# Another engine issues the per-layer row stores, and one gate part moves ahead of a norm

### What does this kernel compute?

```python
h = rmsnorm(x, g_mix)
z = h @ w_in                       # latents, rope key, window q/k/v, and two gates of 1024 columns
q_m = (rmsnorm(c_q) @ w_uq)        # 8 latent-attention heads of 96
kv_m = (rmsnorm(c_kv) @ w_ukv)     # 8 heads of 64 + 64
q_m, k_m = rope(rmsnorm(q_m)), rope(rmsnorm(k_m))
q_w, k_w = rope(rmsnorm(q_s)), rope(rmsnorm(k_s))      # window attention heads
merged = sigmoid(a_mla + b) * (o_m @ w_br_mla) + sigmoid(a_swa + b) * (o_w @ w_br_swa)
x = x + merged @ w_out
x = x + moe(rmsnorm(x))            # 64 experts, top 8, and a shared expert
x = x + sigmoid(rmsnorm(x) @ w_ple_gate + b_ple) * (p @ w_ple_proj)
```

### What was edited?

The four stores of the per-layer rows, with their waits, leave ScalarE's program. SyncE issues them now, behind all of its early loads, on its own DMA queue. In VectorE's program the lower part of the fourth gate block is made ahead of the fourth tile's head norms. Nothing else differs.

```diff
@@ block.sync @@
             sp.dma_start(wuq, w_uq[0].rearrange("(k p) d -> p k d", p=P)).then_inc(d_wu, 16)
             sp.dma_start(wukv, w_ukv[0].rearrange("(k p) d -> p k d", p=P)).then_inc(d_wu, 16)
+            for t in range(NT):
+                sp.wait_ge(a_pp, t + 1)
+                sp.wait_ge(v_pp, t + 1)
+                sp.dma_start(pp_rows[tsl(t)], pp_st[:, t]).then_inc(d_pps, 16)
             for g in range(KD):
@@ block.scalar @@
             def pp_out(t):
                 act.wait_ge(pe_pp, t + 1)
                 act.activation(pp_st[:, t, 0:BANK], bank[2 * (t % 2)][:], ACT.Copy).then_inc(a_pp, 1)
-                act.wait_ge(a_pp, t + 1)
-                act.wait_ge(v_pp, t + 1)
-                act.dma_start(pp_rows[tsl(t)], pp_st[:, t]).then_inc(d_pps, 16)
@@ block.vector @@
-            gate_lower(2); head_norms(3); gate_lower(3)
+            gate_lower(2); gate_lower(3); head_norms(3)
```

### What did one profiled run look like?

One profiled execution on the slowest core, in us unless ns is written; L12 is line 12 of the kernel. 1 busy time (PEld: TensorE's weight loads), 2 busy tenths in 40 slices (PEclk: granted clock), 3 DMA queues, 4 the chain that ended last, 5 costly groups with the idle time before them and its releaser, 6 DMA issues.

```text
span 1246.6 us, 17302 instructions
## 1 busy us (share of the span) xinstructions
PE 1178.9 (95%) x5690; PEld 826.3 (66%) x5690; DVE 876.1 (70%) x1288; ACT 685.3 (55%) x1065; POOL 291.8 (23%) x281
## 2 busy tenths in 40 slices
PE   6899899999999999999999999999999999999098
PEld 3786678777764586466666666666666766666076
DVE  3523772455544435788899989998999899886885
ACT  4322433444433011266888788877887788786321
POOL 2012494000000004133322332232223222321010
PEclk9899999999999999999999999999999999999599
DMA  8402132500012017568999999999999999996781
GB/s 317 163 1 66 35 100 70 203 1 2 1 50 86 34 61 313 216 221 310 380 387 387 382 383 384 391 384 385 388 385 372 372 383 388 378 367 229 313 322 51
DMA packets 57101, 301.17 MB, mean 242 GB/s; under 512 B 10309, under 2 KB 22361, under 8 KB 38490
## 3 DMA queue, kind: packets, MB, share of 16 engines
q1 hardware_dynamic: 40802, 263.77, 55.5%
q0 software_dynamic: 14336, 33.58, 7.7%
q10 hardware_dynamic: 1912, 3.15, 0.7%
HBM read 285.78 MB, written 31.46 MB: 254 GB/s over the span
## 4 chain that ended last, share of the span: by engine, by line
PE 89%; DVE 5%; ACT 2%; issue 1%; POOL 1%; DMA 1%; SPq 0%; ACTq 0%; DVEq 0%; POOLq 0%
PE bank L1844 14%; PE bank L1817 9%; PE bank L1818 8%; PE bank L1819 8%; PE bank L1550 5%; PE bank L1704 5%; PE bank L1821 4%; PE bank L1926 4%; PE bank L1675 4%; PE bank L1728 4%; PE bank L1801 3%; PE bank L1753 2%; PE bank L1645 2%; PE bank L1601 2%; PE bank L1650 2%; PE bank L1596 2%
## 5 line engine op out<-in xcount | busy, mean ns | idle before, releaser
L1351 DVE TENSOR_TENSOR gu_lo<-arena,gu_hi 128x2048 fp32r<-128x2048 f32 (+1 forms) x128 | 258.7, 2021 | 53.5 <-ACT gu_hi L889 53.4
L889 ACT ACTIVATE gu_hi<-arena 128x1024 fp32r<-128x1024 f32 (+1 forms) x192 | 226.5, 1203 | 26.1 <-PE bank L1753 14.1
L666 POOL DMA_INDIRECT y_rows<-arena,idx x64 | 112.2, 1754 | 417.6 <-ACT arena L920 410.3
L1817 PE MATMUL bank<-gu_hi,xT_hi 128*96 128x512 f32 x448 | 180.8, 404 | 0.0
L1818 PE MATMUL bank<-gu_lo,xT_hi 128*96 128x512 f32 x448 | 178.1, 398 | 0.0
L1819 PE MATMUL bank<-gu_hi,xT_lo 128*96 128x512 f32 x448 | 177.4, 396 | 0.0
L1357 DVE TENSOR_TENSOR w_lo<-arena,w_hi 128x2048 fp32r<-128x2048 f32 x64 | 146.3, 2286 | 2.8 <-ACT w_hi L896 2.8
L896 ACT ACTIVATE w_hi<-arena 128x2048 fp32r<-128x2048 f32 x64 | 122.2, 1910 | 0.0
L544 POOL TENSOR_SCALAR rtmp<-ssum 128x1 f32<-128x1 f32 x20 | 7.7, 386 | 391.5 <-ACT arena L863 272.0
L1819 PEld LDWEIGHTS bank<-gu_hi,xT_lo 128*96 128x96 f32 x448 | 72.9, 163 | 31.4
L1817 PEld LDWEIGHTS bank<-gu_hi,xT_hi 128*96 128x96 f32 x448 | 73.1, 163 | 27.8
(11 more groups left out here) (305 smaller groups left out, 2174.5 us busy)
## 6 DMA issues: line engine op xcount, KB each, us to landing
arena<-in_w_exp_gu SPq DMA_DIRECT2D x64, 2048.0 KB, 8.2
arena<-in_w_exp_down SPq DMA_DIRECT2D x64, 1024.0 KB, 8.6
arena<-y_rows SPq DMA_DIRECT2D x16, 1024.0 KB, 7.3
arena<-in_w_in SPq DMA_DIRECT2D x8, 1024.0 KB, 5.3
arena<-in_w_in SPq DMA_DIRECT2D x6, 960.0 KB, 20.0
arena<-in_x SPq DMA_DIRECT2D x8, 512.0 KB, 7.8
arena<-in_w_out SPq DMA_DIRECT2D x1, 4096.0 KB, 13.0
arena<-in_w_ple_gate SPq DMA_DIRECT2D x1, 4096.0 KB, 16.0
```

The source lines that it names most:

```text
L666: pool.indirect_dma_start(y_rows, bass.IndirectOffsetOnAxis(idx[:, i.s8, 1:2], 0), y_sb[0:SLOTS, i.s2], None, bounds_check=last_y, oob_is_ ...
L889: act.activation(gu_hi[h][:, k0 - base:k1 - base], w_gu[i.s4][:, k0:k1], ACT.Copy).then_inc(a_guhi, 1)
L1351: dve.tensor_tensor(gu_lo[i.s4][piece], w_gu[i.s4][:, k0:k1], gu_hi[piece].bitcast(f32), ALU.subtract).then_inc(v_gulo, 1)
L1817: mm(out_gu, xT_hi[:, k], upper, start=k == 0, stop=False)
```

### How fast was the old version?

| what | value |
|---|---|
| median of 3 runs | 1249.93 us |
| the profiled execution's own time | 1248.56 us |
| its span in the profile | 1246.6 us |
| TensorE (PE) busy | 1178.9 us, 95% |
| VectorE (DVE) busy | 876.1 us, 70% |
| ScalarE (ACT) busy | 685.3 us, 55% |
| GpSimd (POOL) busy | 291.8 us, 23% |
| share of TensorE in the chain that ended last | 89% |
| mean granted clock of TensorE | 0.977 |

### What was expected?

TensorE was taken to set the end nearly throughout this stretch, leaving only its waits and slow clock to win: 4.8 + 2.0 + 3.4 = 10.2 us, 1249.9 to 1239.7; predicted 1239.8 us, range 1236.5 to 1244.0.

### Did it help?

Faster: a run takes 0.67% less time than it did.

The changed kernel takes 1241.24 us, the median of 4 runs (1238.67 to 1242.49), beside 1249.76 for the kernel before: ratio 0.9933, 95% interval 0.992 to 0.9945. That is 8.5 us faster, where 10.2 was forecast. Measured once more, later, the same pair gave 1242.79 and 1250.02: ratio 0.9947, interval 0.9935 to 0.996, or 7.2 us.

What follows compares the result with a forecast made beforehand.

Steps and rivals of the forecast that it cites:

- An earlier start of the projection: Input projection on TensorE: without the store ScalarE rounds the weight half earlier, so it starts near 30.1 us; 4.8 us gained.
- the named danger: Start of the projection: the second weight half lands only just before 29 us, so the first part gains nothing.
- The clock kept at full: Start of the projection: with about 1.5 us idle instead of 6.18, TensorE's clock does not fall; 2.0 us gained.
- The gate blocks: Gate projections: 5.5 us gained at the fourth gate, about 2.1 given back before the seventh; net 3.4 us.
- Everything later moves forward as it is: All stages after the gate projections: they shift earlier unchanged, so the 10.2 us sum reaches the end.
- their reader at 98 us: Stores of the per-layer rows: they land far ahead of their reader at 98 us.
- The strongest way to end slower: Late second weight half, and a seventh-gate wait whose clock drop costs more than the second part saves: 1252 us; slower 0.02.

### Why was the prediction right in its main step and too high in its sum?

**The main cause.** Nearly all of the gain is the earlier start of the input projection. TensorE could not start the input projection until all four per-layer tiles were copied out of PSUM, and VectorE's part of that was held up by ScalarE, which stood waiting for VectorE's copy before it could issue a store. Taking the wait away starts the projection at 30.2 us instead of 34.9, and its first 4 us run at full clock instead of half. With the stores moved alone the kernel took 1241.8 us beside 1249.66 (ratio 0.9935, interval 0.9918 to 0.9952); with both parts of the change it took 1241.24 beside 1249.76 (0.9933). Which engine issues them did not matter here: with the stores left on ScalarE but further back in its program the projection started at 30.1 and the kernel took 1242.75.

**An earlier start of the projection, 4.8 us forecast.** Measured 4.7 (34.93 to 30.22). The chain was forecast step by step, the weight half at about 24.2, its lower part at 26, the last copy ending at 30.1; the trace has 24.33, 26.16 and 30.1. The weight half had landed by then, so the named danger, that it might not, was not met.

**The clock kept at full, 2.0 us forecast.** Right: the gate blocks start 6.5 us earlier, 4.7 of it the start, so the clock gave 1.8. That the gap itself caused the slow stretch is shown: with 25 extra matmuls of no use filling it in the kernel before, the projection started at the same 34.93 us, ran at 1.00 instead of 0.50, and the gate blocks came 1.8 us earlier.

**The gate blocks, a net 3.4 us forecast: the step that missed.** This is the second part of the change, the lower part of the fourth gate made before the fourth head norms. The prediction said that 5.5 us would be gained at the fourth gate and 2.1 given back before the seventh, whose lower part would be ready when it was before. The gain was 5.3 (11.8 us of lead at the sixth gate against 6.5 ahead of them; a new wait of 0.3 us at the fifth gate took the rest), but 2.78 us of wait came back and brought more with it.

Two things stood in the sum at nothing. One is a delay: the moved subtraction of VectorE now runs beside GpSimd's power operation of the fourth head norms, which took 3.77 us instead of 2.92. With that the head norms come 0.85 us later, and the window norms and the seventh lower part behind them 0.9 us later, counted from the start of the gate blocks. The Trainium skill, SBUF — State Buffer, section "SBUF: two separate sides", says that a VectorE operation with two SBUF inputs and a GpSimd one that reads SBUF take a shared port pair in turn, whichever starts first holding it for its whole instruction. The trace agrees: the moved subtraction started first, kept its 1.2 us, and ended 1.0 us after the power operation's start, which came out 0.85 us longer. No run here separates this from another cause of the same delay.

The other is the clock, whose fall before the seventh gate was named only among the ways to end slower. Behind the 2.8 us wait it stayed full in one profile of the changed kernel (head transposes at 217.2) and fell in the other (218.7), at a cost of 1.6 us; it fell too in the profile of the kernel before with the fourth lower part moved alone, at 1.5 us.

So in the profiles the net is 2.1 us in the good case (head transposes at 217.2 against 219.3 with the stores moved alone) and 0.6 in the bad one (218.7 against 219.3), where 3.4 were forecast. By medians the fourth lower part moved alone gave 1.05 us (1248.61 beside 1249.66, ratio 0.9986, interval 0.9975 to 0.9997). With the seventh to tenth lower parts moved ahead of the window norms as well, no gate waited and the kernel took 1236.9 us beside 1250.02 (0.9899, interval 0.9884 to 0.9914), while the changed kernel took 1242.79 on the same chip: the give-back was this wait and what hangs on it. The head transposes came 2.8 and 4.3 us ahead of the changed kernel's two profiles; the rest of the 5.9 us between the medians is not explained.

**"Everything later moves forward as it is": only by work.** In the profiles the lead was 8.8 us at the head transposes and 6.8 at the end. The work between is the same; TensorE lost about 3.4 us of clock at the branch product, near 370 us, in the kernel before, and 4.7 at the router, near 470, in the changed one. All eight profiles have one of these two drops, and the two of the changed kernel not the same one. This makes the time of one execution uncertain by some 2 us, an estimate from the changed kernel's 4 runs, which lie 3.8 us apart, and a forecast can't place it.

**The sum, 10.2 us forecast, 8.5 measured.** The gate step alone, at 1.05 us instead of 3.4, would put it 2.35 too high. The stores moved alone gave 7.9 us where their two terms came to 6.8; with an interval from 6.0 to 10.2 us that extra is not shown to be real. So that the total came within 1.7 us is in part luck, and how that gap divides between the gate step and the drops later on is not settled.

**What waits for the stores.** The prediction put their reader at 98 us. The rows are read back only at 1174.5 us; at 98 us run the first copies that may start only once the stores have landed. In the changed kernel such copies run at 91.9 us and the stores had landed by 45, so nothing waited for them.

The strongest way to end slower that was named, a late weight half and a clock drop before the seventh gate, was half real: the drop came in some profiles, the late half in none, and where the drop came, the second part's gain at the head transposes was used up only in part (0.6 and 0.5 us were left).

### What carries over to other kernels?

Look for an engine that waits for another's result only in order to issue a DMA: everything behind it in its program is late by that wait, though nothing there needs it; moving the issue a few steps back in the same program did as well here as giving it to another engine (6.9 and 7.9 us, with overlapping intervals). Price a gap of TensorE with its clock, here 4.7 us of waiting and 1.8 us of slow running after it. When a part is moved forward on a busy engine, follow the next few parts of the same kind down to the one that now comes late, and ask what runs beside the moved one: here 2.8 us of the 5.3 won came back three blocks later.

### What did the runs show of the hardware?

- TensorE's clock after a gap, by the granted clock of the rows: behind 6.2 us of idle it was at its lower level (1.2 GHz, shown as 0.50) for 4.1 us; behind 3.78 us it fell in all four profiles that had such a wait, at a cost of 1.6 to 2.8 us; behind 2.8 us in two of three; behind 1.2 to 1.4 us at the start of the projection in none of five. It also fell around the branch product, near 370 us, where TensorE waits 1.2 and 0.7 us, in six of eight profiles, and at the router, near 470, where it waits 1.2 us, in the other two. The Trainium skill, TensorE: Matmul & The Clock Gate, section "What's actually happening", calls the number of slow matmuls at a kernel's start "run-variable". The two profiles of the changed kernel show such a variation in the middle of a kernel, with 1.00 and 0.57 in the same 4 us.
- Matmuls that do nothing useful made a kernel faster: 25 in a gap of 6.2 us, 2.4 us (ratio 0.9979, interval 0.9969 to 0.9988).
- The four stores landed 13.2 us (median) after issue from SyncE's queue, behind the loads in the same queue, and 6.4 from ScalarE's. The first instruction that waits for them runs at 91.9 us, so the later landing cost nothing.
